# Two transformer blocks on one core: norms that put their token scale to the products' results, squares added on GpSimd, and expert tiles gated two ahead

## The chip, the cores and the metric

The kernel runs on one core of one Trainium2 chip. The metric is the device time of one execution, in microseconds (us).

## The reference, cut to what matters

256 tokens with 2048 features pass through two blocks. Norms stand between all stages; each divides a token by the root of its mean square and multiplies by a gain per feature.

```python
def rms_norm(x, g):
    y = x * lax.rsqrt(jnp.mean(x * x, axis=-1, keepdims=True) + RMS_EPS)
    return y * g

# block 1
h = rmsnorm(x, norm_attn);  proj = h @ w_in            # 2048 -> 5796: three kinds of attention
x = x + concatenate([o_a, o_b, o_c]) @ w_out
h = rmsnorm(x, norm_mlp);   x = x + conv_ffn(h, w_up, conv_w, conv_b, w_down)   # 2 x 5632 wide
x = rmsnorm(x, norm_final)
# block 2
n = rms_norm(x, attn_norm)
c_q, c_kv, k_r, x_r, y_r, ga, gr = split(n @ w_in)
y_attn = mla(rms_norm(c_q, q_norm) @ w_uq, rms_norm(c_kv, kv_norm) @ w_ukv, k_r)
y_rnn = rglru(conv(x_r)) * gelu(y_r) @ w_rnn_o
x = x + (sigmoid(ga) * y_attn + sigmoid(gr) * y_rnn) @ w_out
x = x + peer_ffn(rms_norm(x, ffn_norm))                # 16384 experts, 128 a token
gate = sigmoid(rms_norm(x, ple_norm) @ w_ple_gate)
out = rms_norm(x + gate * (p @ w_ple_proj), final_norm)
```

The experts are computed densely: gelu of the products with all of peer_u, then times a gate that is zero but for the chosen experts, then the products with all of peer_v.

## The kernel before

Activations lie transposed: XT holds 16 tiles of 128 features by 256 tokens. Weights come from HBM in pieces of up to 128 x 1024 fp32. Each piece is split into a high half (ACT, line 1389: a copy rounded to fp32r) and a low half (DVE, line 1626: piece minus high half), and each product is three fp32r matmuls: high x high, high x low, low x high (THREE). The activations are split likewise; H is the pair of halves of the normalised activations.

A list of steps is written out by hand and each engine's program walks it in order, doing its own share of each step and waiting on semaphores; so the order of steps is the order of each engine's queue, SP's and POOL's too. `linT` (line 183) is a product of one 128-column weight tile: for 16 feature tiles two pieces, 48 matmuls of 256 columns, then an `evac` step that takes the result from PSUM. `linN` gives results with tokens on partitions. `place_loads` (line 980) puts loads and splits into the list: five raw buffers, four pairs of halves; a split is placed at the end of a piece, into the halves freed one piece earlier, so three pieces lie split ahead of PE.

A norm (`rmsnorm`, line 244) squares each tile on ACT (line 1398), sums over features by an fp32 product with ones on PE (line 1132, step "sq"), makes the inverse root of 128 x 256 broadcast values (lines 1634, 1402, 1637), multiplies each tile by gain and inverse on DVE (line 1645), copies the high half on ACT (line 1406) and subtracts on DVE (line 1650). Products that read the norm wait for these tiles. Where a norm follows a loop of residual products (w_out, w_down, w_out_2, w_ple_gate), the squares of tile n - 1 stand in the list behind product n. Between stages a `fence` makes every engine wait for the others.

Stages in order of time: norm_attn and projections of block 1, attention woven with products, w_out (until about 657 us); norm_mlp, w_up with a convolution of three taps (evac "up", lines 1331 and 1557) and w_down; norm_final and attn_norm_2, one after the other; latent products, q_norm and kv_norm, 16 recurrences woven with attention (about 1466 to 1930); gates, w_attn_o, w_rnn_o, w_out_2; ffn_norm_2, peer queries, 128 products with peer_u (evac "gelu", line 1375) with the choice of experts on DVE beside them (about 2413 to 3243); the values loop (until about 4118); merging, ple_norm_2, embeddings, w_ple_gate (until 4274); final_norm_2.

In the values loop (line 916) expert tile e is multiplied by its gates on DVE (line 1901), copied to a high half on ACT (line 1490), its low half made on DVE (line 1904), and then two pieces of peer_v are multiplied with it, 24 matmuls of 512 columns (line 1282) into all eight PSUM banks. `gated_in` loads four tiles and their gates on POOL's queue, two groups ahead, into three slots. The tile's step stands directly ahead of its products.

## Time and profile before

| what | us |
|---|---|
| median of 3 runs | 4283.63 |
| lowest, highest | 4281.67, 4290.39 |
| the profiled execution's own time | 4290.85 |
| its span, first to last instruction | 4289.1 |
| busy in it: PE, DVE, ACT, POOL | 4006.9, 2422.8, 1881.7, 529.8 |
| mean granted TensorE clock, as a share of full speed | 0.975 |

Engines: PE is the matmul engine (PEld its weight loads), DVE VectorE, ACT ScalarE, POOL GpSimd, SP SyncE, which issues most DMAs. In the views a row names line, engine, operation, output <- inputs. In brackets stands the idle time of that engine directly before, and what ended it. Matmuls overlap, so the busy time of PE contains tails, and the distance of two starts says more than a duration.

### The profile page before, as it was taken

Reading aid. Unit: us, or ns where it says so; the run is one execution under the profiler, and the core shown is the slowest. Engines: PE = TensorE matmul, PEld = TensorE weight load, DVE = VectorE, ACT = ScalarE, POOL = GpSimd, SP = SyncE. Lnnn points to the kernel's source line nnn. Section 1 sums busy time; section 2 is a strip of 40 time slices with the busy share of each in tenths; the row PEclk is TensorE's granted clock in tenths of the full one; section 3 lists DMA queues with packets and bytes.
Section 4 is the critical chain, followed back from the end, with each engine's and each line's share of the span. In section 5 each row is a group of like instructions: output and inputs, shape, how many; then the busy total and the mean of one; then the engine's idle time right before and its main releaser. Section 6 shows DMA issues by size and latency. Waiting matters only on the chain.

```text
span 4289.1 us, 66799 instructions
## 1 busy us (share of the span) xinstructions
PE 4006.9 (93%) x28456; PEld 3693.4 (86%) x28456; DVE 2422.8 (56%) x4045; ACT 1881.7 (44%) x2769; POOL 529.8 (12%) x357
## 2 busy tenths in 40 slices
PE   7999999999999889989999999999998888888887
PEld 6886889999999889879999999999996666666667
DVE  3454466666666667775555677774444444444454
ACT  3333345444444456654444455554443333333343
POOL 0000000000000000000000188887000000000000
PEclk8898999999999999999999999999999999999999
DMA  4432346666665444445666588888765666666533
GB/s 143 152 124 77 97 131 203 209 219 224 208 188 175 133 131 137 145 134 174 184 185 181 168 194 203 206 200 213 232 203 180 195 193 196 196 193 195 184 118 111
DMA packets 266409, 743.44 MB, mean 173 GB/s; under 512 B 60478, under 2 KB 87518, under 8 KB 265983
## 3 DMA queue, kind: packets, MB, share of 16 engines
q1 hardware_dynamic: 215422, 688.69, 51.9%
q0 software_dynamic: 50688, 50.49, 5.8%
q8 instruction: 223, 3.65, 0.4%
q14 instruction: 76, 0.61, 0.0%
HBM read 703.23 MB, written 35.83 MB: 172 GB/s over the span
## 4 chain that ended last, share of the span: by engine, by line
PE 75%; DVE 11%; ACT 7%; issue 2%; DMA 0%; ACTq 0%; SPq 0%; DVEq 0%
PE ps L1109 59%; PE ps L1282 9%; DVE spl L1626 4%; ACT sph L1389 4%; PE ps L1118 2%; PE ps L1207 1%; DVE t L1904 1%; PE ps L1132 1%; ACT t L1490 1%; PE ps L1235 1%; DVE t L1901 1%; DVE t L1645 1%; PE ps L1217 1%; DVE t L1819 1%; DVE hcat L1650 0%
## 5 line engine op out<-in xcount | busy, mean ns | idle before, releaser
L1109 PE MATMUL ps<-hcat,sph 128*128 128x256 f32 x11968 | 2205.1, 287 | 49.6 <-DVE spl L1626 18.2
L1626 DVE TENSOR_TENSOR spl<-raw,sph 128x1024 fp32r<-128x1024 f32 (+2 forms) x1292 | 1532.6, 1192 | 1246.7 <-ACT sph L1389 1240.3
L1109 PEld LDWEIGHTS ps<-hcat,sph 128*128 128x128 f32 x11968 | 1885.0, 194 | 76.3 <-DVE hcat L1650 28.1
L1389 ACT ACTIVATE sph<-raw 128x1024 fp32r<-128x1024 f32 (+2 forms) x1292 | 1319.2, 1027 | 1108.7 <-PE ps L1109 701.6
L1109 PE MATMUL ps<-hcat,spl 128*128 128x256 f32 x5984 | 1702.7, 285 | 0.0
L1109 PEld LDWEIGHTS ps<-hcat,spl 128*128 128x128 f32 x5984 | 1158.3, 194 | 0.0
L1282 PE MATMUL ps<-sph,t 128*128 128x512 f32 x2048 | 678.7, 402 | 125.7 <-DVE t L1904 125.7
L1950 POOL DMA_INDIRECT gates_scratch<-t x256 | 463.6, 1811 | 1349.1 <-ACT sph L1389 1268.8
L1109 PE MATMUL ps<-t,sph 128*128 128x256 f32 x3360 | 609.9, 283 | 9.1 <-DVE spl L1626 6.5
L1282 PEld LDWEIGHTS ps<-sph,t 128*128 128x128 f32 x2048 | 385.5, 188 | 268.0 <-DVE t L1904 181.1
L1109 PEld LDWEIGHTS ps<-t,sph 128*128 128x128 f32 x3360 | 519.3, 189 | 14.2 <-DVE spl L1626 7.7
L1109 PE MATMUL ps<-t,spl 128*128 128x256 f32 x1680 | 470.7, 280 | 0.0
L1282 PE MATMUL ps<-spl,t 128*128 128x512 f32 x1024 | 405.3, 396 | 0.0
L1109 PEld LDWEIGHTS ps<-t,spl 128*128 128x128 f32 x1680 | 317.6, 189 | 0.0
L1282 PEld LDWEIGHTS ps<-spl,t 128*128 128x128 f32 x1024 | 193.0, 188 | 41.0
L1960 POOL DMA_DIRECT2D t<-park_scratch x32 | 24.0, 752 | 995.2 <-DVE t L1901 989.6
L1490 ACT ACTIVATE t<-t 128x256 fp32r<-128x256 f32 x128 | 53.2, 416 | 207.4 <-DVE t L1901 207.4
L1435 ACT ACTIVATE t<-t 128x128 f32<-128x128 f32 (+1 forms) x120 | 54.4, 454 | 192.2 <-DVE t L1743 163.2
L1375 ACT ACTIVATE t<-ps 128x256 f32<-128x256 f32 x128 | 49.3, 385 | 200.2 <-PE ps L1109 200.1
L1557 DVE SCALAR_TENSOR_TENSOR t<-ps,vec,t 128x255 f32<-128x255 f32 (+1 forms) x176 | 84.9, 482 | 60.2 <-ACT t L1331 55.1
L1331 ACT ACTIVATE t<-ps,vec 128x256 f32<-128x256 f32 x88 | 49.7, 564 | 120.9 <-PE ps L1109 120.9
L1207 PE MATMUL ps<-t 64*128 64x128 f32 (+3 forms) x304 | 90.6, 388 | 8.5 <-DVE t L1738 8.5
(216 smaller groups left out, 2256.1 us busy)
## 6 DMA issues: line engine op xcount, KB each, us to landing
raw<-in_u_dense SPq DMA_DIRECT2D x256, 512.0 KB, 4.6
raw<-in_peer_v SPq DMA_DIRECT2D x256, 512.0 KB, 3.8
raw<-in_w_up SPq DMA_DIRECT2D x176, 512.0 KB, 4.5
raw<-in_w_down SPq DMA_DIRECT2D x80, 512.0 KB, 4.2
raw<-in_w_in SPq DMA_DIRECT2D x52, 512.0 KB, 3.8
gates_scratch<-t POOLq DMA_DIRECT2D x32, 512.0 KB, 2.9
raw<-in_w_xr SPq DMA_DIRECT2D x32, 512.0 KB, 5.1
raw<-in_w_yr SPq DMA_DIRECT2D x32, 512.0 KB, 3.7
```

What stands on the lines that cost most here:

```text
L1109: ins = e.matmul(o, lhsT=a[c][:, j * 128:(j + 1) * 128], rhs=L["x"][d][:, n, :], start=k0 + j + c + d == 0, stop=k0 + j == last and c == 1)
L1118: ins = e.matmul(o, lhsT=L["x"][c][:, n, i * 128:(i + 1) * 128], rhs=a[d][:, j * w:(j + 1) * w], start=n + c + d == 0, stop=n == last and ...
L1207: ins = e.matmul(u["s"][:, 0:nk], lhsT=l, rhs=m, start=j == 0, stop=j == len(u["qk"]) - 1)
L1282: ins = e.matmul(bank[4 * i + 2 * half + cb].ap, lhsT=c[x][:, i * 128:(i + 1) * 128], rhs=v[y][:, 512 * cb:512 * cb + 512], start=n + x + ...
L1331: e.activation(L["buf"], o, ACT.Identity, bias=vcol("conv_b", n), scale=vcol("conv_w", n)).then_inc(*A.up(("cv", L["id"])))
L1375: e.activation(L["dst"], o, ACT.Gelu_apprx_tanh).then_inc(*A.up(ev))
L1389: e.activation(spl_ap[p["spl"]][0][:, 0:p["n"]], raw_ap[p["raw"]][:, 0:p["n"]], ACT.Copy).then_inc(*A.up(("hi", s[1])))
L1435: e.activation(b, b, ACT.Exp, bias=c[:, 3:4], scale=scale, accum_out=c[:, 4 + n:5 + n]).then_inc(*A.up(("e", job["id"], n)))
L1490: e.activation(o[0], t, ACT.Copy).then_inc(*A.up(("ch", n)))
L1557: e.scalar_tensor_tensor(out=L["buf"][:, j:S], in0=o[:, 0:S - j], scalar=vcol("conv_w", 88 * j + n), in1=L["buf"][:, j:S], op0=ALU.mult, o ...
L1626: e.tensor_tensor(l[:, 0:p["n"]], raw_ap[p["raw"]][:, 0:p["n"]], h[:, 0:p["n"]].bitcast(fp32), ALU.subtract).then_inc(*V.up(("lo", s[1])))
L1950: e.indirect_dma_start(out=D["gates_flat"], out_offset=bass.IndirectOffsetOnAxis(ap=epos[:, i, c:c + 1], axis=0), in_=gat[:, i, c:c + 1], ...
```

## The change

A norm no longer multiplies its tiles by the inverse root. `prepare` makes, for each tile as it becomes ready, the high half of tile x gain on ACT ("high"), its square on ACT, and the low half by one DVE operation ("low", tile x gain - high); the squares are added up on GpSimd in one 128 x 256 tile. `scale` puts off two steps by one piece each: "stat" (sums over features by four small products, inverse root of 128 x 2 values) and "spread" (a diagonal of the scales, times ones on PE, copied to a 128 x 256 tile R). Each product that reads the norm has its result multiplied by R on DVE, or by a scalar per token where tokens lie on partitions, before what was done with it; products that ACT took from PSUM (q, up, xr, yr, gates, gelu, half of the copies) are now taken by DVE, and ACT works in SBUF. The taps of a convolution and the gated unit come one piece later. norm_final and attn_norm_2 become one step with two sums of squares; XT itself is normalised tile by tile among the latent products ("x1"). At the end, tiles are finished 12 on DVE and 4 on GpSimd. The toe products, which make the attention's bias rows, follow the first product; vec is loaded ahead of x. Four attention tiles are split into HX, a buffer of their own, so that H is free for the next norm's tiles during the last part of w_out. The gated step of expert e + 2 stands between the two halves of expert e. The diff, cut:

```diff
+    soon = []
+
+    def later(ticks, do):
+        soon.append([ticks, do])
+
+    def tick():
+        due = [x for x in soon if x[0] <= 1]
+        for x in soon:
+            x[0] -= 1
+        soon[:] = [x for x in soon if x not in due]
+        for x in due:
+            x[1]()
+
+    def flush():
+        while soon:
+            tick()
...
+            tick()
...
+    def prenorm(gain, src, nkt, pair, free=(), R=None, twice=None):
+        n = norms[0]
+        norms[0] += 1
+        return {"id": new(), "gain": gain, "src": src, "nkt": nkt, "pair": pair, "free": list(free), "late": [],
...
+    def low(N, most=0):
+        while len(N["late"]) > most:
+            step("low", N, N["late"].pop(0))
+
+    def prepare(N, k, key):
+        step("high", N, k, key)
+        for c in range(2 if N["twice"] else 1):
+            b, before = None, list(total_free[0]) if c == 0 else N["twice"][2]
+            if k:
+                b = SQ.next()
+                before = list(b.free)
+                b.free = [("sqp", N["id"], k, c)]
+            step("sq", N, k, c, key, b and b.ap, before)
+        if N["pair"]:
+            N["late"].append(k)
+        N["keys"].append(("hl", N["id"], k))
+        low(N, 1)
+
+    def scale(N):
+        low(N)
+        total_free[0] = [("rb", N["id"])]
+
+        def sums():
+            s = PS.next()
+            step("stat", N, s.ap, list(s.free))
+            s.free = [("R", N["id"])]
+            later(1, lambda: step("spread", N, s.ap))
+        later(1, sums)
+        return N
...
+    for k in range(16):
+        prepare(N1, k, xt[k])
+    ht = scale(N1)["keys"]
...
+    go(to_q(30, 0))
+    for v in range(4):
+        s = PP.next()
+        step("toe", v, s.ap, list(s.free))
+        s.free = [("toe_sb", v)]
+    for j in range(1, 6):
...
+    hx = al(8 * S, f32r).rearrange("p (k c t) -> p k c t", c=2, t=S)
+    HX = hx[:, :, 0, :], hx[:, :, 1, :]
...
+        into, k = (HX, tile - 6) if 6 <= tile < 10 else (H, tile)
+        step("halves", ("os", tile), into, k, oT[:, tile, :], [ot[tile]] + h_free)
...
+    step("mark", "w_out_1")
+    N2 = prenorm("norm_mlp", XT, 16, H, [("P", "w_out_1")])
     for n in range(16):
-        go(residual([D["w_out"][n, :, 768:1280]], H, os_, n, (6, 7, 8, 9)))
+        go(residual([D["w_out"][n, :, 768:1280]], HX, os_[6:10], n))
         if n:
-            sq(sums, xt[n - 1])
+            prepare(N2, n - 1, xt[n - 1])
+    prepare(N2, 15, xt[15])
+    h2 = scale(N2)["keys"]
     fence()
     st.close()
...
+    step("mark", "ups")
+    N4 = prenorm("gfa", XT, 16, H, [("P", "ups")], twice=("norm_final", RT, [("V", "ups")]))
+    down(*before, N4)
+    prepare(N4, 15, xt[15])
+    n4 = scale(N4)["keys"]
     step("fence", "block2")
     st.close()
...
+    def gated(e):
+        if e < 128:
+            if e % 4 == 0:
+                gated_in(e // 4 + 2)
+            b, t, c = group[e // 4], CB.next(), CQ.next()
+            step("gated", e, [x[:, e % 4, :] for x in b.ap], t.ap, list(t.free), c.ap, list(c.free))
+            b.free = [("gm", e)]
+            t.free = [("c", e)]
+            ready[e] = c
+
+    gated(0)
+    gated(1)
     for e in range(128):
...
-        if e % 4 == 0:
-            gated_in(e // 4 + 2)
-        b, t, c = group[e // 4], CB.next(), CQ.next()
-        step("gated", e, [x[:, e % 4, :] for x in b.ap], t.ap, list(t.free), c.ap, list(c.free))
-        b.free = [("gm", e)]
-        t.free = [("c", e)]
         for half in range(2):
             p = piece(D["peer_v"][128 * e:128 * e + 128, COLS * half:COLS * half + COLS])
             step("take", p)
-            step("values", e, half, p, c.ap, before if e == 0 else [])
+            step("values", e, half, p, ready[e].ap, before if e == 0 else [])
             step("give", p)
-        c.free = [("used", p)]
+            if half == 0:
+                ready[e].free = [("used", p + 1)]
+                gated(e + 2)
     for half in range(2):
...
+        e.dma_start(vec[:, :], D["vec"]).then_inc(*vec_in.up(("vec",), 16))
...
+            elif k == "stat":
+                _, N, ps, before = s
+                q.wait_ge(*done(("ones",)))
+                for x in before:
+                    q.wait_ge(*done(x))
+                sums = [total] + ([N["twice"][1]] if N["twice"] else [])
+                for c, t in enumerate(sums):
+                    q.wait_ge(*done(("sqp", N["id"], N["nkt"] - 1, c)))
+                    for i in range(2):
+                        ins = e.matmul(ps[:, 2 * c + i:2 * c + i + 1], lhsT=t[:, i * 128:(i + 1) * 128],
+                                       rhs=ones[:, 0:1], start=True, stop=True)
+                ins.then_inc(*P.up(("ss", N["id"])))
+            elif k == "spread":
+                _, N, ps = s
+                if N["twice"]:
+                    q.wait_ge(*done(("dg1", N["id"])))
+                    e.matmul(ps[:, 0:S], lhsT=ones[:, :], rhs=N["R"], start=True, stop=True).then_inc(*P.up(("rb1", N["id"])))
+                    q.wait_ge(*done(("R1", N["id"])))
+                q.wait_ge(*done(("dg", N["id"])))
+                e.matmul(ps[:, S:2 * S], lhsT=ones[:, :], rhs=total, start=True, stop=True).then_inc(*P.up(("rb", N["id"])))
             elif k == "toe":
...
             elif kind == "gelu":
-                q.wait_ge(*done(L["end"][i]))
-                for x in L["after"]:
-                    q.wait_ge(*done(x))
-                e.activation(L["dst"], o, ACT.Gelu_apprx_tanh).then_inc(*A.up(ev))
+                q.wait_ge(*done(("sc", L["id"], 0)))
+                e.activation(L["dst"], L["dst"], ACT.Gelu_apprx_tanh).then_inc(*A.up(ev))
...
+            elif k == "high":
+                _, N, n, key = s
+                q.wait_ge(*done(("vec",)))
+                q.wait_ge(*done(key))
+                for x in N["free"]:
+                    q.wait_ge(*done(x))
+                if N["pair"]:
+                    e.activation(N["pair"][0][:, n, :], N["src"][:, n, :], ACT.Copy, scale=gain_of(N, n)
...
+            elif kind == "gelu":
+                q.wait_ge(*done(L["end"][i]))
+                q.wait_ge(*done(("R", N["id"])))
+                for x in L["after"]:
+                    q.wait_ge(*done(x))
+                e.tensor_tensor(L["dst"], o, N["R"], ALU.mult).then_inc(*V.up(("sc", L["id"], 0)))
...
+            elif k == "low":
+                _, N, n = s
+                q.wait_ge(*done(("hh", N["id"], n)))
+                e.scalar_tensor_tensor(out=N["pair"][1][:, n, :], in0=N["src"][:, n, :], scalar=gain_of(N, n),
+                                       in1=N["pair"][0][:, n, :].bitcast(fp32), op0=ALU.mult, op1=ALU.subtract
+                                       ).then_inc(*V.up(("hl", N["id"], n)))
...
+                r, id_, size = N["rn"], N["id"], 1.0 / (128 * N["nkt"])
+                q.wait_ge(*done(("ss", id_)))
+                q.wait_ge(*done(("cst",)))
+                e.tensor_scalar(r[:, 0:2], ps[:, 0:2], size, 1e-6, ALU.mult, ALU.add).then_inc(*V.up(("dev", id_)))
+                q.wait_ge(*done(("sd", id_)))
+                e.reciprocal(r[:, 0:2], r[:, 0:2]).then_inc(*V.up(("rn", id_)))
+                q.wait_ge(*V.now())
...
+                for i in range(2):
+                    e.tensor_scalar(total[:, i * 128:(i + 1) * 128], cc("ident"), r[:, i:i + 1], None, ALU.mult
+                                    ).then_inc(*V.up(("dg", id_)))
...
+                q.wait_ge(*done(("rb", N["id"])))
+                e.tensor_copy(N["R"], ps[:, S:2 * S]).then_inc(*V.up(("R", N["id"])))
...
+            elif k == "x1":
+                n = s[1]
+                q.wait_ge(*done(("R1", N4["id"])))
+                e.scalar_tensor_tensor(out=XT[:, n, :], in0=XT[:, n, :], scalar=vcol("norm_final", n), in1=N4["R1"],
+                                       op0=ALU.mult, op1=ALU.mult).then_inc(*V.up(("x1", n)))
...
+            elif k == "sq" and s[2]:
+                _, N, n, c, key, b, before = s
+                into = N["twice"][1] if c else total
+                q.wait_ge(*done(("sqa", N["id"], n, c)))
+                if n > 1:
+                    q.wait_ge(*done(("sqp", N["id"], n - 1, c)))
+                e.tensor_tensor(into, into, b, ALU.add).then_inc(*G.up(("sqp", N["id"], n, c)))
+            elif k == "finish" and s[2] == "G":
+                n = s[1]
+                q.wait_ge(*done(("R", N7["id"])))
+                q.wait_ge(*done(("hh", N7["id"], n)))
+                e.tensor_tensor(fin[:, n, :], fin[:, n, :], N7["R"], ALU.mult).then_inc(*G.up(("fin", n)))
```

## Rows read from the trace of the kernel before

**Rows 1.** The page, part 1: busy us of each engine, share of the span, instructions.
```profile
PE 4006.9 (93%) x28456; PEld 3693.4 (86%) x28456; DVE 2422.8 (56%) x4045; ACT 1881.7 (44%) x2769; POOL 529.8 (12%) x357
```

**Rows 2.** Stretches: length, busy us (instructions) of each engine, clock, DMA share, GB/s.
```profile
core 0: us, PE busy (x) PEld busy (x) DVE busy (x) ACT busy (x) POOL busy (x), PEclk, DMA share, GB/s
1405.60:1409.00 3.40, 3.40 (x17) 3.28 (x15) 1.83 (x4) 1.43 (x3) 0.00 (x0) 0.50 0.43 105
1600.00:1930.00 330.00, 304.45 (x2286) 284.83 (x2284) 240.73 (x503) 201.53 (x361) 0.00 (x0) 0.97 0.46 141
2500.00:2900.00 400.00, 400.00 (x3341) 400.00 (x3340) 286.05 (x664) 205.41 (x272) 341.76 (x188) 1.00 0.86 202
3300.00:4100.00 800.00, 691.58 (x2832) 522.81 (x2832) 378.86 (x472) 286.39 (x355) 41.71 (x56) 1.00 0.61 192
```

**Rows 3.** Who waited for whom: us in total, times, longest us.
```profile
PE ps L1282 <- DVE t L1904: 125.7, 128, 9.2
PE ps L1109 <- DVE hcat L1650: 18.1, 4, 4.6
```

**Rows 4.** Timeline of the values loop: start us, us, what, idle before it, releaser.
```profile
3260.19 0.50 PE L1282 MATMUL ps<-sph,t 128*128 128x512 f32 x1 [0.92 <-DVE t L1904]
3265.59 0.42 DVE L1901 TENSOR_TENSOR t<-t 128x256 f32<-128x256 f32 x1
3266.49 0.42 DVE L1904 TENSOR_TENSOR t<-t 128x256 fp32r<-128x256 f32 x1 [0.48 <-ACT t L1490]
3266.97 0.50 PE L1282 MATMUL ps<-sph,t 128*128 128x512 f32 x1 [0.92 <-DVE t L1904]
3267.53 0.63 PE L1282 MATMUL ps<-sph,t 128*128 128x512 f32 x2
3270.33 0.63 PE L1282 MATMUL ps<-sph,t 128*128 128x512 f32 x2
```

**Rows 5.** Timeline of the start: the first squares, and the first products.
```profile
4.53 1.90 ACT L1398 ACTIVATE t<-XT 128x256 f32<-128x256 f32 x5 [2.52 <-DMA XT<-in_xT]
44.24 0.80 PE L1109 MATMUL ps<-hcat,sph 128*128 128x256 f32 x2 [16.22 <-DVE spl L1626]
```

**Rows 6.** Timeline between the attention products and the feed-forward block.
```profile
657.29 0.42 DVE L1553 TENSOR_TENSOR XT<-ps,XT 128x256 f32<-128x256 f32 x1
657.86 0.95 POOL L1934 MEMSET t<- 128x1024 f32 x1 [657.41 <-DVE XT L1553]
663.54 0.80 PE L1109 MATMUL ps<-hcat,sph 128*128 128x256 f32 x2 [4.50 <-DVE hcat L1650]
674.91 0.55 ACT L1331 ACTIVATE t<-ps,vec 128x256 f32<-128x256 f32 x1
```

**Rows 7.** Timeline between the two blocks: last residual, first copy of the second.
```profile
1435.02 0.42 DVE L1553 TENSOR_TENSOR XT<-ps,XT 128x256 f32<-128x256 f32 x1
1466.48 0.36 ACT L1337 ACTIVATE t<-ps 128x256 f32<-128x256 f32 x1
```

**Rows 8.** Timeline of the w_out loop on PE: two squares' products.
```profile
632.48 0.59 PE L1132 MATMUL ps<-sqs,ones 128*128 128x256 f32 x2
634.34 0.59 PE L1132 MATMUL ps<-sqs,ones 128*128 128x256 f32 x2
```

**Rows 9.** Timeline of the w_ple_gate loop on PE: two squares' products.
```profile
4260.23 0.70 PE L1132 MATMUL ps<-sqs,ones 128*128 128x256 f32 x2 [0.78 <-ACT sqs L1398]
4267.45 0.70 PE L1132 MATMUL ps<-sqs,ones 128*128 128x256 f32 x2 [0.78 <-ACT sqs L1398]
```

**Rows 10.** Timeline of PE among the recurrences: the squares of q_norm.
```profile
1544.57 5.01 PE L1132 MATMUL ps<-t,ones 128*128 128x256 f32 x12 [6.72 <-ACT t L1398]
```

**Rows 11.** Groups by line and shape: count, busy us, mean ns, idle before.
```profile
L1626 DVE TENSOR_TENSOR spl<-raw,sph 128x512 fp32r<-128x512 f32 x48 | 32.6, 690 | 10.3 <-ACT sph L1389 10.1
L1645 DVE SCALAR_TENSOR_TENSOR t<-XT,vec,nrm 128x256 f32<-128x256 f32 x96 | 43.8, 478 | 0.2
L1389 ACT ACTIVATE sph<-raw 128x512 fp32r<-128x512 f32 x48 | 30.0, 625 | 26.2 <-PE ps L1109 26.2
```

More of the change, by code:

```diff
@@ L293, in program @@
     gts = al(72).rearrange("p (i c) -> p i c", i=2)
-    bias = tiles(al(24 * S))
+    bias1 = tiles(al(12 * S))
     ots = al(16 * S)
@@ L818, in program @@
     ppT = [al(S) for _ in range(2)]
-    NT = Ring([Slot(pq[:, i, :]) for i in range(5)])
-    t_n5 = rmsnorm(XT, "ffn_norm_2", 16, xt, NT, pair=H, sums=sums)
     step("load_sk")
-    step("mark", "pq")
     tpq = [None] * 16
```

496 lines of the change are left out of this document (258 added, 238 removed).

## The prediction, made before the changed kernel was run

> **What bounds the kernel now.** Read the page's busy times first, then the stretches, then the waits, then the timeline at each place where PE waits. PE is busy 93% of the span [rows 1], so at most 282 us are idle by that count, and they are not spread evenly. In the u_dense stage PE is busy for all of 400 us at a granted clock of 1.00, 0.120 us for each of 3341 matmuls; in the values stage it is busy 691.58 of 800 us at the same clock [rows 2]. The waits name that loss: PE waited 125.7 us, 128 times, for DVE's line 1904, the low half of a gated tile; and four times 4.5 us for the first normalised tile of a norm [rows 3]. The rest is work that PE does for the norms (fp32 products of squares) and the slow first product behind each norm. So three things are to be priced: the values loop, the places where a norm stands between two stages, and what is loaded onto DVE in exchange.
>
> **1. Gated tiles two ahead.** In the values loop one expert takes 3266.97 - 3260.19 = 6.78 us. DVE's first gated product starts at 3265.59, its low half ends at 3266.91, and PE starts 0.06 us later, after 0.92 us of idle [rows 4]: the tile is made when PE has nothing else. With no wait the pitch inside an expert counts: twelve matmuls from 3267.53 to 3270.33, 0.233 us each [rows 4], so 24 take 5.60 us. The saving is 1.18 x 127 = 149 us. It is more than the idle 0.92 x 127 = 117, as the busy time contains the tail of a last matmul that nothing overlaps. What is late next: splits would have to feed two pieces in 5.60 us; DVE has 378.86 busy us in 800 and ACT 286.39 [rows 2], that is 3.2 and 2.4 us an expert. The DMA rate would rise from 192 to 192 x 6.78 / 5.60 = 232 GB/s, at a share of 0.61 x 1.21 = 0.74, under the 0.86 of the u_dense stage [rows 2]. The new order also moves POOL's loads of parked groups two tiles ahead; the slot they wait for is that of a tile already gated, and the data is used eight tiles later, so I cost that at nothing. In front of the first tile two gelu passes now lie in a row (DVE, then ACT): +0.5 us, within rounding. **-149 us.**
>
> **2. The start.** Now the first squares start at 4.53 and the first product at 44.24 [rows 5]. After, ACT copies with the gain and squares, 32 passes of 0.38 to 0.42 us, some 13 us; vec is loaded ahead of x, +1 us; then one split, 1.05 on ACT and 1.2 on DVE (nearly twice [rows 11]). First product near 21: -23 us. In exchange the four toe products, which lay in the idle start, come behind the first product, and the second needs the bank whose scaled copy waits for the statistic: two scaled copies and two bias copies of 0.42 to 0.55 us in turn with PE, +4 (0 to 6), statistic and spreading +1. SP stores toe after nine weight loads instead of before them; its readers come much later. **-18 us** (-14 to -21).
>
> **3. Four places where a norm divides two stages.** From the last w_out product (its residual starts at 657.29) to the end of the first w_up product (its evacuation at 674.91) pass 17.6 us [rows 6], of which a product of 48 matmuls needs 48 x 0.120 = 5.7: 11.9 us are lost, in idle and in the pace at which DVE hands out tiles. After, PE waits at the fence for the last tile alone: residual 0.42, copy 0.42, square 0.40, add 0.7, hand-overs 0.3: 2.3 us; statistic and spreading about 1 us of PE; and a stretch at the lower clock, such as 1405.6 to 1409 where half the clock is granted for 3.4 us [rows 2], 1.7 us. Lost then 5.0, gained 6.9. The chain of the statistic (DVE, ACT's square root, DVE, two 128x128 products with the identity) holds DVE and ACT some 2 us with the next splits queued behind; PE has three pieces ready, 3 x 24 x 0.120 = 8.6 us, so that is hidden. Ahead of ffn_norm_2 and ple_norm_2 PE waits likewise [rows 3]: 6.5 and 7. Between the blocks it is two norms: 1466.48 - 1435.02 = 31.5 us [rows 7], 25.7 lost. After: fence 3.3 (two squares), the twofold statistic with a copy between its two spreading products 5 us of PE's time, clock 2.5: 10.8, gained 15. **-35 us** (-25 to -40).
>
> **4. Squares off PE.** In a loop where PE sets the pace they cost what the period has over the products: from 632.48 to 634.34 is 1.86 us for 12 matmuls [rows 8], so 0.42. In w_out_2 all of it returns, -6. In the last passes of w_out DVE has split 0.69, residual 0.42, low half 0.48 [rows 6, 11] = 1.59 us against PE's 1.44, so 1.65 with hand-overs: -3. In the last of w_down there are two squares, ACT has 0.63 + 0.42 + 0.40 + 0.42 = 1.87 [rows 11]: 0. In the w_ple_gate loop the period is 7.22 us with 0.78 of idle [rows 9], since PE waits for a square queued behind the sigmoid; after, 5.75: -1.47 x 15 = -22. Among the recurrences PE waits 6.72 us for the squares of q_norm and again for kv_norm's, as ACT's queue stands behind a recurrence [rows 10]; both go, with ten squares and the lower clock behind them, but the next split is about 2 us late there: -17. **-48 us** (-38 to -52).
>
> **5. Scaling on DVE.** Every product's result now passes DVE once, 0.42 us as in [rows 6]. In u_dense 70 products in 400 us add 29 to DVE's 286 [rows 2], 79% busy; PE's 8.6 us of ready pieces hide it, so 0 (to +15 if the cover is gone). It adds a second hand-over, DVE before ACT, and behind DVE's wait stand splits that need the same matmuls' end anyway. In the attention stage of block 2 PE is not full, 304.45 of 330 us, with DVE 240.73 [rows 2], as recurrences hold DVE; scaling adds some 0.4 us x 50, and each recurrence starts 0.5 later: +8 (0 to 15). In block 1 q passes go from ACT to DVE, +3. **+11 us** (0 to +30).
>
> **6. Adds on GpSimd.** The trace shows none. The nearest row is its memset of 1024 columns, 0.95 us [rows 6]: a quarter of that, 0.24, from below; three streams in place of one, 0.7, from above, which I take. The Trainium skill (GPSIMD Engine Reference, Elementwise — side-by-side cycle accounting) gives 4497 ns for 2048 columns, an estimate of 0.56 here; by it the sum would be lower by 1 us. Hidden in each loop above, unless DVE is held up (rival B, 0 to +28): I take **+6**, near the end that no row contradicts.
>
> At the end the chain of the last norm gains the reciprocal of 256 columns and loses an extra copy, an add, and the scaling: 0 (0 to 3).
>
> **Sum:** -149 - 18 - 35 - 48 + 11 + 6 = -233. The profiled execution took 4290.85 us, its span 4289.1, so 4058; it lies 7.2 above the median of the runs, 4283.63, so by that **4050 us**.
>
> **Rivals.** *A: the values loop stops at its busy time*, 0.864 x 6.78 = 5.86 us an expert [rows 2], because something other than the gated tile sets it (a split, a bank): 32 us less, 4082. Against: the pitch in [rows 4]. *B: an add on GpSimd and a DVE operation with two SBUF inputs exclude each other.* Then in the last w_down loop the split, the low half and two adds stand in a row, 0.69 + 0.48 + 1.4 = 2.57 against 1.84 now, +12; in w_out 1.87 against 1.65, +3.5; at the start 1.18 against 0.82 a tile, +6; in merging +4; at the end +3: 28, 22 more than counted, 4072. No row here has both at once. It is a rule of the Trainium skill (SBUF — State Buffer, SBUF: two separate sides: the shared port pair is an exclusive lock), and speaks against this change. *C, slower than before: DVE's scaling holds up the splits at each product.* Some 360 products get a new pass; if PE waited for DVE's 0.42 and ACT's 0.42 behind it each time, 302 us more, 4350. It decides from 0.65 us a product; u_dense, with 0 us idle, has the cover, the block 2 attention hasn't. *D: the tiles ahead don't help*, as the two tiles' slots or group loads make PE wait as long: no 149, 4199.
>
> **How the numbers follow.** Forecast 0.57, A 0.12, B 0.24, C 0.03, D 0.04. The range takes in A and B and the bounds of the terms: below, all terms at their good ends give 4050 - 6 - 3 - 5 - 4 - 11 = 4021; above, A or B with 10 to 15 us of DVE: 4095. A change within 0.2% of the time is about what a measurement can't tell from none. Only C is slower: faster 0.96, same 0.01, slower 0.03.
>
> **What would show it.** Values: a period near 5.6 us and PE's wait for the gated tile gone; a period near 5.9 or a wait for a split is A. First product at 21 us. No fp32 square products on PE; a first product behind each fence of about 6 us. The w_ple_gate period 5.75. In B, adds far longer than 0.7 us or low halves longer than 0.48 where they meet. In C, new idle of PE in u_dense and w_up behind the split. I am wrong if the values loop keeps 6.78, or if u_dense loses more than 20 us.

## The result: 4119.8 us, a gain of 167 us where 233 were forecast

The changed kernel takes 4119.84 us (median of four runs, 4113.68 to 4125.31) beside 4287.01 for the kernel before on the same chip: a ratio of 0.9611, interval 0.9589 to 0.9632. The direction was right; the time lies 70 us above the forecast of 4050 and 25 us above the range. The profiled execution took 4115.08 us (span 4113.2), so the two profiles are 175.8 us apart where the sum said 233 (the last section says where most of the 8.6 us between 175.8 and the medians' 167.2 lie).

The page of the changed kernel, part 1, answers [rows 1]: PE has 78 us less to do and DVE 110 more.

```profile
PE 3928.4 (96%) x28266; PEld 3664.7 (89%) x28266; DVE 2532.6 (62%) x4344; ACT 1877.4 (46%) x2731; POOL 610.1 (15%) x474
```

**Where the time came from and went.** Both kernels read the same 1292 weight pieces in the same order, so the start of ACT's high-half copy of the k-th piece (line 1389 before, 1471 after) is a clock that runs through both traces. The table is worked out from these starts, in us; a copy runs some three pieces ahead of PE, so the borders between stages are rough.

```
piece, what follows it                   before    after  after-before   change up to next row   forecast
   0  block 1, start                      41.9     20.0      -21.9        +8.3   (-13.6 in all)   -18
  40  attention of block 1, w_out        193.9    180.3      -13.6        -7.9                      0
 144  border to the feed-forward block   647.6    626.1      -21.5        -8.7                     -7
 150  w_up, w_down                       674.0    643.8      -30.2       +42.0                      0
 405  border between the blocks         1404.6   1416.4      +11.8       -13.4                    -15
 424  latents, q_norm, kv_norm          1468.9   1467.3       -1.6       -10.3                    -17
 456  recurrences, attention            1591.8   1580.0      -11.9       +24.3                     +8
 560  gates, w_out_2, ffn_norm_2        1947.1   1959.5      +12.4       -12.7                    -12.5
 720  peer queries, u_dense             2421.2   2420.9       -0.3         0.0                      0
1000  values                            3233.9   3233.6       -0.3      -147.7                   -149
1256  ple_norm_2, w_ple_gate, end       4110.7   3962.7     -148.0       -27.9                    -29
      (end of the span)                 4289.1   4113.2     -175.9
```

The forecast's adds on GpSimd, +6, have no row of their own. Two rows carry the miss: the feed-forward block loses 42 us that had been costed at nothing, the recurrences 24 in place of 8.

Stretches of the changed kernel (columns as in [rows 2]), the first of them in the w_up products; then, of the kernel before, w_up and the recurrences:

```profile
705.00:770.00 65.00, 60.60 (x487) 58.58 (x486) 40.68 (x61) 29.47 (x41) 2.66 (x5) 1.00 0.66 204
1580.00:1943.60 363.60, 318.70 (x2335) 297.80 (x2335) 267.61 (x568) 206.22 (x358) 0.00 (x0) 0.95 0.43 132
2500.00:2900.00 400.00, 400.00 (x3341) 400.00 (x3340) 310.39 (x730) 206.75 (x272) 337.76 (x198) 1.00 0.86 202
3300.00:3900.00 600.00, 600.00 (x2573) 483.04 (x2572) 344.12 (x429) 260.10 (x322) 40.21 (x54) 1.00 0.74 235
```

```profile
720.00:785.00 65.00, 65.00 (x544) 65.00 (x544) 42.63 (x57) 32.52 (x44) 2.66 (x5) 1.00 0.73 233
1591.80:1930.80 339.00, 310.70 (x2334) 290.92 (x2335) 248.85 (x516) 208.43 (x374) 0.00 (x0) 0.97 0.46 142
```

In the values PE is now busy for all of 600 us. In w_up it was full, and is so no longer, though DVE has 40.68 us of 65 to do and ACT 29.47: neither engine is full. Who waited for whom in the changed kernel (us in total, times, longest) says what has come in:

```profile
PE ps L1192 <- DVE spl L1749: 52.2, 37, 22.5
...
PE ps L1376 <- DVE t L2067: 9.1, 1, 9.1
```

```profile
ACT t L1459 <- DVE t L1693: 261.8, 128, 3.1
ACT t L1423 <- DVE t L1671: 192.3, 88, 3.1
...
ACT t L1450 <- DVE t L1671: 36.3, 16, 3.2
ACT t L1444 <- DVE t L1671: 35.9, 16, 6.5
```

The wait for the gated tile has gone from 128 times to one (line 2067). New is that ACT waits for DVE's scaling: at each of 128 u_dense products (line 1693), 88 of w_up and 32 of x_r and y_r (line 1671).

The timeline of DVE and then of ACT in w_up, over one pair of products (96 matmuls, for which PE needs 96 x 0.120 = 11.52 us), shows what this does:

```profile
710.72 1.22 DVE L1749 TENSOR_TENSOR spl<-raw,sph 128x1024 fp32r<-128x1024 f32 x1 [0.52 <-ACT sph L1471]
711.86 0.42 DVE L1671 TENSOR_TENSOR t<-ps,rt 128x256 f32<-128x256 f32 x1
713.90 1.23 DVE L1749 TENSOR_TENSOR spl<-raw,sph 128x1024 fp32r<-128x1024 f32 x1 [1.62 <-ACT sph L1471]
715.04 1.00 DVE L1760 SCALAR_TENSOR_TENSOR t<-t,vec 128x255 f32<-128x255 f32 x2
...
719.12 1.22 DVE L1749 TENSOR_TENSOR spl<-raw,sph 128x1024 fp32r<-128x1024 f32 x1 [1.62 <-ACT sph L1471]
...
721.75 0.43 DVE L1942 TENSOR_TENSOR t<-t 128x256 f32<-128x256 f32 x1 [0.48 <-ACT t L1550]
...
723.61 1.22 DVE L1749 TENSOR_TENSOR spl<-raw,sph 128x1024 fp32r<-128x1024 f32 x1 [0.52 <-ACT sph L1471]
```

```profile
712.32 0.60 ACT L1423 ACTIVATE t<-t,vec 128x256 f32<-128x256 f32 x1 [1.63 <-DVE t L1671]
712.82 1.99 ACT L1471 ACTIVATE sph<-raw 128x1024 fp32r<-128x1024 f32 x2
717.54 0.60 ACT L1423 ACTIVATE t<-t,vec 128x256 f32<-128x256 f32 x1 [2.73 <-DVE t L1671]
718.05 1.04 ACT L1471 ACTIVATE sph<-raw 128x1024 fp32r<-128x1024 f32 x1
721.30 0.42 ACT L1550 ACTIVATE t<-t 128x256 f32<-128x256 f32 x1 [2.20 <-DVE t L1760]
722.21 0.42 ACT L1508 ACTIVATE t<-t 128x256 fp32r<-128x256 f32 x1 [0.49 <-DVE t L1942]
722.53 1.04 ACT L1471 ACTIVATE sph<-raw 128x1024 fp32r<-128x1024 f32 x1
```

And of PE, its waits in this stretch:

```profile
712.00 0.51 PE L1192 MATMUL ps<-hcat,sph 128*128 128x256 f32 x2 [0.81 <-DVE spl L1749]
...
724.88 0.50 PE L1192 MATMUL ps<-hcat,sph 128*128 128x256 f32 x2 [0.81 <-DVE spl L1749]
```

Read them crosswise: the split on DVE, then the scaling behind it (711.86), then ACT's first tap (712.32), then ACT's next high half (712.82), for which DVE's next split waits 1.62 us (713.90). Each engine waits for the other in turn, also behind the second product: taps, gelu (721.30), product (721.75), its high half (722.21), the next piece's high half (722.53), split (723.61). The pattern returns after 723.61 - 710.72 = 12.89 us, 1.37 more than PE needs; PE waits 0.81 us for a split at 712.00 and at 724.88. Once the three ready pieces are used up, this ring of hand-overs is the pace.

### The profile page after: what moved, and what is told of

Same layout as the page of the kernel before. It is cut to its first block, busy times and chain, and to the rows that moved or that the text cites. A ratio compares the mean times of both kernels' runs of the same rounds, so it can differ in the third digit from the quotient of the medians.

```text
span 4113.2 us, 67140 instructions
## 1 busy us (share of the span) xinstructions
PE 3928.4 (96%) x28266; PEld 3664.7 (89%) x28266; DVE 2532.6 (62%) x4344; ACT 1877.4 (46%) x2731; POOL 610.1 (15%) x474
## 4 chain that ended last, share of the span: by engine, by line
PE 76%; DVE 14%; ACT 6%; issue 2%; POOL 1%; DMA 0%; SPq 0%; DVEq 0%; ACTq 0%; POOLq 0%
PE ps L1192 51%; PE ps L1376 17%; DVE spl L1749 6%; ACT sph L1471 4%; PE ps L1201 2%; DVE t L1760 2%; PE ps L1301 1%; PE ps L1329 1%; DVE t L1671 1%; DVE t L1982 1%; PE ps L1311 1%; PE ps L1253 1%; POOL total L2102 1%; DVE t L1942 0%; ACT t L1550 0%
## 5 line engine op out<-in xcount | busy, mean ns | idle before, releaser
L1192 PE MATMUL ps<-hcat,sph 128*128 128x256 f32 x11840 | 2175.8, 286 | 64.7 <-DVE spl L1749 37.1
L1192 PE MATMUL ps<-t,sph 128*128 128x256 f32 x3488 | 633.7, 284 | 32.2 <-DVE spl L1749 15.1
L1376 PE MATMUL ps<-sph,t 128*128 128x512 f32 x2048 | 646.2, 397 | 9.1 <-DVE t L2067 9.1
L1192 PEld LDWEIGHTS ps<-t,sph 128*128 128x128 f32 x3488 | 542.1, 191 | 40.0 <-DVE spl L1749 19.9
L1192 PE MATMUL ps<-t,spl 128*128 128x256 f32 x1744 | 493.2, 283 | 0.0
L2125 POOL DMA_INDIRECT gates_scratch<-t x256 | 439.4, 1716 | 124.2 <-issue 76.4
L2102 POOL TENSOR_TENSOR total<-total,sqs 128x256 f32<-128x256 f32 x98 | 88.3, 901 | 1961.7 <-ACT sqs L1496 1957.8
L1459 ACT ACTIVATE t<-t 128x256 f32<-128x256 f32 x128 | 53.4, 417 | 261.8 <-DVE t L1693 261.8
L1423 ACT ACTIVATE t<-t,vec 128x256 f32<-128x256 f32 x88 | 52.9, 602 | 192.3 <-DVE t L1671 192.3
L1760 DVE SCALAR_TENSOR_TENSOR t<-t,vec 128x255 f32<-128x255 f32 (+2 forms) x224 | 107.6, 481 | 8.3 <-ACT t L1423 4.0
```

Of the source, the lines that this page charges most:

```text
L1192: ins = e.matmul(o, lhsT=a[c][:, j * 128:(j + 1) * 128], rhs=L["x"][d][:, n, :], start=k0 + j + c + d == 0, stop=k0 + j == last and c == 1)
L1376: ins = e.matmul(bank[4 * i + 2 * half + cb].ap, lhsT=c[x][:, i * 128:(i + 1) * 128], rhs=v[y][:, 512 * cb:512 * cb + 512], start=n + x + ...
L1423: e.activation(L["buf"], L["u"], ACT.Identity, bias=vcol("conv_b", n), scale=vcol("conv_w", n)).then_inc(*A.up(("cv", L["id"])))
L1459: e.activation(L["dst"], L["dst"], ACT.Gelu_apprx_tanh).then_inc(*A.up(ev))
L1760: e.scalar_tensor_tensor(out=b[:, j:S], in0=L["u"][:, 0:S - j], scalar=w, in1=b[:, j:S], op0=ALU.mult, op1=ALU.add).then_inc(*V.up(("ev", ...
L2102: e.tensor_tensor(into, into, b, ALU.add).then_inc(*G.up(("sqp", N["id"], n, c)))
```

## The experiments

All are the changed kernel with the edit told, but for one that starts from the kernel before. Each run's median stands behind its heading, to be read against the changed kernel's 4119.8. The runs were made in several rounds, in which the kernel before took 4287 to 4292 us, and the changed kernel's own four runs lie 12 us apart; so a difference of a few us between two medians says little, and what an edit did in its stage is taken from the pieces' clock.

### One place in ACT's queue, in w_up (4072.9)

ACT's first tap goes from the product's end into the step "taps", one piece later.

```diff
-            elif kind == "up":
+            elif k == "taps" and s[1]["kind"] == "up":
+                L, n = s[1], s[1]["n"]
                 q.wait_ge(*done(("sc", L["id"], 0)))
...
                 e.activation(L["buf"], L["u"], ACT.Identity, bias=vcol("conv_b", n), scale=vcol("conv_w", n)
```

> The changed kernel, with one step moved: in the w_up products ACT's first tap of the convolution (0.60 us, line 1423) stands one piece later, in front of DVE's other taps, and no longer directly behind DVE's scaling. Base: the changed kernel, median 4119.8. Theory 'chain': in w_up ACT and DVE wait for each other in turn (split on ACT, split on DVE, scaling, first tap, next split, taps, gelu, product, high half), 12.88 us for a pair of products for which PE needs 11.52; taking scaling and first tap out of this chain saves 2 x 0.95 us, so PE sets the pace: period 11.5, some 30 us of the 35 lost in the feed-forward block come back, about 4088. Rival 'load': DVE simply has too much to do since it scales each result; an order of ACT's queue changes nothing: period 12.9, 4120.

47 us came back: ratio to the kernel before 0.9504 (0.9485 to 0.9523). By the pieces' clock the feed-forward block now costs 3.1 us more than before the change, not 42, so 38.9 us came back in the block itself. With the same passes on DVE, PE is full again (stretch), and ACT's high halves wait for PE to give buffers back, as they should, not for DVE (timeline of ACT):

```profile
690.00:755.00 65.00, 65.00 (x544) 65.00 (x543) 46.09 (x67) 34.09 (x45) 3.20 (x6) 1.00 0.73 229
```

```profile
692.05 0.60 ACT L1474 ACTIVATE t<-t,vec 128x256 f32<-128x256 f32 x1 [0.35 <-DVE t L1672]
693.51 1.06 ACT L1464 ACTIVATE sph<-raw 128x1024 fp32r<-128x1024 f32 x1 [0.87 <-PE ps L1192]
696.39 1.06 ACT L1464 ACTIVATE sph<-raw 128x1024 fp32r<-128x1024 f32 x1 [1.82 <-PE ps L1192]
```

DVE makes the same passes in both kernels, so its load is ruled out as the cause here. ACT's wait for the scaling fell from 192.3 us to 27.2 (who waited for whom):

```profile
ACT t L1474 <- DVE t L1672: 27.2, 44, 2.6
```

More came back in the block than the 30 us expected, as PE's waits ahead of w_down, five of 1.7 us, went too.

### The gated unit later (4076.6), and both (4072.5)

```diff
-        later(1, joined)
+        later(2, joined)
...
+            later(1, cut)
```

> The changed kernel, with another step moved: the gated unit's gelu and product stand one piece behind the taps, and the high and low half of the result one more piece later; the first tap stays where it is. Chain: gelu, product and high half, 1.2 us of waiting in turn, leave the chain of 12.88: about 11.7 a pair, 4092. Load: no change, 4120.

> The changed kernel with the first tap one piece later, gelu and product one, halves another piece later, and without the emptying of the postponed steps ahead of each w_down but the last (there PE waits 1.7 us five times). Chain: nothing in w_up waits in turn, period 11.52 for a pair, and the feed-forward block takes what it took before the change: 35 to 39 us less than the changed kernel, 4081 to 4085. Load: 4112 at most (1.7 x 5 back).

Here gelu and product come one piece behind the taps, the halves one more. Opening the ring at this place does the same (0.9509), and both together no more than one (0.9501): once PE sets the pace, there is nothing left to win. Both expectations lay some 10 to 15 us too high; 7 us of that come from taking the block's loss as 35 us, where the pieces' clock has 42, and the rest isn't accounted for.

### The recurrences: ACT's tap (4108.8), the scaling left out (4088.3), the passes kept (4089.3)

The first moves ACT's first tap of x_r as above. The second lets ACT and DVE read x_r and y_r from PSUM:

```diff
-                q.wait_ge(*done(("sc", L["id"], 0)))
+                q.wait_ge(*done(L["end"][i]))
...
-                e.activation(L["xc"], L["u"], ACT.Identity, bias=vcol("conv_b_2", n), scale=vcol("conv_w_2", 48 + n)
+                e.activation(L["xc"], o, ACT.Identity, bias=vcol("conv_b_2", n), scale=vcol("conv_w_2", 48 + n)
```

The third adds, at the place of the scaling, a DVE pass that nobody waits for:

```diff
+                e.tensor_tensor(L["u"], N["R"], N["R"], ALU.mult)
```

> The changed kernel with one step moved in the attention stage of block 2: in the x_r products of the 16 recurrences ACT's first tap (line 1444) stands one piece later, in front of DVE's other taps, not directly behind DVE's scaling. Base: the changed kernel, median 4119.8; from the first piece behind kv_norm's start to the end of the stage it takes 24 us longer than the kernel before (by the splits' times, 1580.0 to 1959.5 against 1591.8 to 1947.1). Theory 'order': as in w_up, splits stand behind an ACT instruction that waits for DVE's scaling; 13 recurrences get 0.5 to 1 us each back, 4107 to 4113. Rival 'load': DVE, held by recurrences for 7 us at a time, carries 26 more scalings of 0.42 us, half of 28 copies that ACT did, and 8 more passes of the rotated parts, 20 us in all, and nothing hides them; the order of ACT's queue gives nothing, 4120.

> The changed kernel with the scaling of the x_r and y_r products left out (their results are not multiplied by the norm's scale; ACT and DVE read them from PSUM as in the kernel before, taps at the product's end). 32 passes of 0.42 us of DVE and 32 hand-overs fewer, of which 26 in the 24 us. Order: the hand-overs are what costs, so most of the 24 us go, some 18: 4102. Load: 26 x 0.42 = 11 us, 4109. If neither xr nor yr matters: 4120.

> As the kernel without the scaling of x_r and y_r (their results stay without the norm's scale; ACT reads them from PSUM and waits for no pass of DVE), but DVE still makes a pass of the same length (128x256, two operands in SBUF, 0.42 us) at the place where the scaling stood, whose result nobody reads. Base: that kernel, 4088.3; the changed kernel, 4119.8 (25 us apart in their profiles). Load: the passes' own time is what costs: 11 us and more return, 4100 to 4110. Wait: the time was ACT's waiting for the scaling, with splits behind it: 4088 to 4094.

By the pieces' clock, between pieces 440 and 560 the tap gave 11.6 us, leaving the scaling out 27.3, and keeping the passes without the wait 25.4. So 32 passes of DVE cost next to nothing: what is lost hangs on the order, 11.6 us of it on the one wait that the first run moves. Without the scaling the recurrences take 341.9 us, nearly the 339.0 of the kernel before again, where the changed kernel has 363.6 (rows above):

```profile
1573.10:1915.00 341.90, 309.64 (x2336) 289.16 (x2334) 255.67 (x537) 203.52 (x356) 0.00 (x0) 0.98 0.44 141
```

The granted clock was 0.97 before, 0.95 in the changed kernel with its longer waits of PE, 0.98 here. In the two kernels that read PSUM, DVE's taps also stand at the product's end again; how much of the 16 us beyond ACT's tap is y_r's wait and how much the later taps wasn't told apart.

### Half of the copies back on ACT (4111.9)

```diff
+            elif kind == "copy" and L.get("eng") == "A":
+                e.activation(L["dst"], o, ACT.Copy)
```

> The changed kernel with half of the copies of the latent, query and key products back on ACT, as in the kernel before, and there without the norm's scale (left out for these). 16 passes of 0.42 us fewer on DVE among the heads' products. Load: 14 x 0.42 = 6 us back, 4114. Order: the copies wait for nothing but their product on either engine, so 0 to 2, 4118 to 4120.

4.2 us between pieces 440 and 560, where 6 or 0 to 2 were expected: it decides nothing. The median's 8 us contain about 3 at the start (see the last section).

### Both taps late (4063.6), and three orders that were to be better

> The changed kernel with ACT's first tap one piece later both in w_up and in the x_r products: the two edits that gave 47 and 11 us alone. If they are independent places: 4119.8 - 47 - 11 = 4062. If the feed-forward block's lateness had hidden some of the other: more than 4066.

The two places are independent: by the pieces' clock 38.9 us come back between pieces 150 and 405 and 11.7 between 440 and 560, as in the two runs alone (38.9 and 11.6). The ratio to the kernel before is 0.9481 (0.9465 to 0.9497). This version beats both kernels and leaves nothing of the computation out.

```diff
-        step("rec", j, sr.ap, rw.ap, got[0], got[1], s.ap, list(s.free), sr_free)
+        later(1, rec)
...
+                if kind == "yr":
+                    later(1, lambda: step("yrest", L))
```

> As the kernel with both first taps late, and in each recurrence what follows the scaling of the y_r product (ACT's square, tanh, three DVE passes) and the recurrence itself one piece later. Reason: in the changed kernel PE waits in the attention stage and ahead of it for the recurrences' own products (line 1338) behind DVE's taps, now late: 2.7, 2.3, 1.9, 4.6, 1.7 and 3.2 us. If that is what is left: 8 to 15 us less than with both taps late, 4047 to 4054. Rival: DVE's time in the stage is the limit, 267.6 busy of 363.6 us with waits of its own, and the order gives nothing, 4062; a recurrence that ends later may hold its buffers longer and make the next wait, 4066.

It took 4081.9, 18 us more than with both taps late. The waits for the recurrences' own products are nearly gone, but PE now waits for the copies of the heads' short products (first both taps late, then this run):

```profile
PE ps L1192 <- DVE t L1688: 12.9, 6, 3.2
```

```profile
PE ps L1200 <- DVE t L1688: 38.8, 8, 7.7
```

What y_r's scaling and the recurrence put on DVE holds it for some 7 us; one piece later these lie ahead of products that need DVE at once.

```diff
+            if first:
+                tick()
+                step("evac", L, 0)
             step("give", p)
```

Here the evacuation of up, x_r and y_r stands ahead of the split that is due at the product's end ("give").

> The changed kernel with the evacuation of w_up, x_r and y_r products (DVE's scaling, ACT's first tap or square) ahead of the split that falls due at the product's end, in place of behind it; taps, gated unit and recurrence where the change has them. ACT then waits for one pass of 0.42 us, not for the split on both engines before it. If what costs is the split standing between: as much as with both first taps late, 56 us less than the changed kernel's 4119.8, and more in the recurrences, where y_r's square gains as well: 4050 to 4064. If any wait of ACT for DVE costs: 4090 or more.

> Both first taps one piece later (4063.6), and y_r's scaling and square ahead of the split at the product's end. Of the 27 us that leaving out the scaling of x_r and y_r gave, 12 came back with the tap alone; the other 13 to 15 should be y_r's: 4049 to 4052. If y_r's wait is not what is left: 4063.

Both missed: 4117.8, of which w_up gave 17.6 us back (pieces 150 to 405) and the recurrences lost 15.6 (440 to 560), and 4083.9, 20 worse than with both taps late. The split that falls due at a product's end needs halves that were given back one piece earlier; behind the evacuation it waits for this product's end, and then for the whole chain. In w_up with the scaling first, ACT still waited 2.7 and 0.8 us in turn at the tap, and both high halves came behind it; in the recurrences ACT's square, DVE's passes and the tanh now all stand ahead of the split. So it isn't enough to shorten ACT's wait: what waits for another engine has to stand where no due split is behind it.

### The adds left out (4107.7), and on DVE (4137.7)

```diff
+                if n < N["nkt"] - 1:
+                    at["sqp", N["id"], n, c] = done(("sqa", N["id"], n, c))
+                    continue
```

> The changed kernel with the adds of squares on GpSimd left out but for the last of each norm (so the statistics leave out most of the squares); all else as it was. Theory 'exclusion' (a GpSimd add and a DVE operation that reads two SBUF operands hold each other up, as the 512-column splits of 1.22 us beside an add against 0.69 elsewhere say): the loop of w_out's last part goes from 2.03 to about 1.66 us a product and the last w_down from 2.02 to 1.87, 5 + 2 us; the waits of PE at the boundaries lose what the adds trail behind: 1 us, 3 (twofold) and 1, the start 3; together some 15 us, 4105. Rival 'hidden': adds run beside the rest and only the last one is waited for: 3 us, 4117.

> The changed kernel with the adds of squares on DVE behind the low halves, 0.42 us each, in place of GpSimd. Exclusion: a GpSimd add takes DVE's time anyway (512-column split 0.797 us in the mean beside adds, 0.687 without; low half 0.652 and 0.478), so little changes: w_out's period 2.0 us as before; in the last w_down with two adds a tile 0.69 + 0.41 + 0.48 + 0.84 = 2.42 against 2.02, +5, and the boundaries lose the trail of slow adds, -4; 4116 to 4124. Hidden: adds on GpSimd cost DVE nothing, so 47 us more of DVE's time in places where it sets the pace cost 15 us or more, 4135.

The groups by shape (count, busy us, mean ns), first of the changed kernel, then without the adds:

```profile
L1767 DVE SCALAR_TENSOR_TENSOR hcat<-XT,vec,hcat 128x256 fp32r<-128x256 f32 x64 | 40.3, 652 | 4.0 <-ACT hcat L1482 3.9
L1749 DVE TENSOR_TENSOR spl<-raw,sph 128x512 fp32r<-128x512 f32 x48 | 38.2, 797 | 4.2 <-ACT sph L1471 3.9
L2102 POOL TENSOR_TENSOR total<-total,sqs 128x256 f32<-128x256 f32 x98 | 88.3, 901 | 1961.7 <-ACT sqs L1496 1957.8
```

```profile
L1767 DVE SCALAR_TENSOR_TENSOR hcat<-XT,vec,hcat 128x256 fp32r<-128x256 f32 x64 | 30.2, 478 | 6.9 <-ACT hcat L1482 6.9
L1749 DVE TENSOR_TENSOR spl<-raw,sph 128x512 fp32r<-128x512 f32 x48 | 33.0, 687 | 6.0 <-ACT sph L1471 5.6
```

A low half takes 652 ns where adds run and 478 where none do, a 512-column split 797 and 687; in the last w_down, where both engines are always at it, such a split takes 1.22 us. They do hold each other up. In that loop (changed kernel, the rows of POOL and DVE alone):

```profile
1435.58 1.18 POOL L2102 TENSOR_TENSOR total<-total,sqs 128x256 f32<-128x256 f32 x1
1436.42 0.62 DVE L1767 SCALAR_TENSOR_TENSOR hcat<-XT,gfa,hcat 128x256 fp32r<-128x256 f32 x1
1436.72 0.92 POOL L2102 TENSOR_TENSOR rt<-rt,sqs 128x256 f32<-128x256 f32 x1
1436.97 1.22 DVE L1749 TENSOR_TENSOR spl<-raw,sph 128x512 fp32r<-128x512 f32 x1
1437.61 1.18 POOL L2102 TENSOR_TENSOR total<-total,sqs 128x256 f32<-128x256 f32 x1
1438.12 0.41 DVE L1665 TENSOR_TENSOR XT<-ps,XT 128x256 f32<-128x256 f32 x1
```

The ends (start plus duration) come one behind the other: add 1436.76, low half 1437.04, add 1437.64, split 1438.19, add 1438.79. The steps between them, 0.28, 0.60, 0.55 and 0.60, make up the period of 2.03 us, so these four run strictly in turn. The residual, which reads one of its operands from PSUM, takes its usual 0.41 us in the middle of an add. (The Trainium skill, SBUF — State Buffer, SBUF: two separate sides, has the shared port pair as an exclusive lock: the one that starts first has it for the whole instruction, and the other blocks. The trace agrees.) Leaving the adds out gives 9.6 us by the profiles, some 3 of which are the start's clock: 7. The expectation's 15 had w_out's loop as slower than it was: its period is 1.49 us in the changed kernel and 1.41 without the adds; only the last three products, where wider splits come in, take 2.0.

On DVE the same adds cost 18 us by the medians, 17 by the pieces' clock between pieces 405 and 440. That is the number of the rival 'hidden' (4135), but not its reason, as the rows above show the exclusion. In the last w_down the period goes from 2.03 to 3.19 us: ACT's squares, with its next high half behind them, wait 1.42 us each time for an add on DVE that frees their buffer, and DVE's split waits for that high half. It is a ring again. In this order GpSimd is the better place.

### Tiles ahead: alone (4137.7), and one in place of two (4121.1)

```diff
-    gated(1)
...
-                gated(e + 2)
+                gated(e + 1)
```

> The kernel before with one part of the change alone: expert tiles gated two ahead. Forecast of this part: -149, so 4287 - 149 = 4138, with a period of 5.60 us an expert. Rival 'gated tile not alone': part of the gain in the values loop needs ACT or DVE freed elsewhere; then the period stays near 5.86 us, 4170.

> The changed kernel with expert tiles gated one ahead in place of two. The tile's three steps (0.42, 0.42, 0.42 and two hand-overs of 0.06) stand behind the split that waits for the end of the expert's first piece, 1.04 + 1.15: ready some 3.6 us after that piece where the next expert starts 2.8 us after it. If steps and split stand in a row like this: about 0.8 us lost an expert, 100 us more, 4220. If ACT's and DVE's shares overlap (ACT copies the high half while DVE still splits): 5.6 to 5.8 us, 4120 to 4145, and one tile ahead were enough.

In the kernel before, tiles two ahead alone bring 4289.8 - 4137.7 = 152 us where 149 were forecast. In the changed kernel one tile ahead is as good as two (the values take 0.4 us more by the pieces' clock). The expectation had the split ahead of the tile wait for the end of the expert's first piece; it needs only the end of the piece before that, at which the expert starts. In the trace that split starts on ACT at 3500.54, the tile is ready at 3504.10, and the next expert starts 5.60 us after this one: 2.0 us are left.

## Why the prediction was wrong, and where it was right

**Right: the values.** From one gated product on DVE to the next the period is 3508.54 - 3502.94 = 5.60 us, as forecast from [rows 4]; -147.7 against -149. Rival A (5.86) and D are out.

```profile
3502.94 0.42 DVE L2064 TENSOR_TENSOR t<-t 128x256 f32<-128x256 f32 x1
...
3508.54 0.42 DVE L2064 TENSOR_TENSOR t<-t 128x256 f32<-128x256 f32 x1
```

**Right: the w_ple_gate loop** (5.75 forecast from [rows 9], 4094.96 - 4089.20 = 5.76), **w_out_2 with its norm** (-12.5, -12.7), u_dense (0, 0.0), the end.

```profile
4089.20 0.42 DVE L1699 TENSOR_TENSOR t<-ps,rt 128x256 f32<-128x256 f32 x1 [1.97 <-PE ps L1192]
...
4094.96 0.42 DVE L1699 TENSOR_TENSOR t<-ps,rt 128x256 f32<-128x256 f32 x1 [3.96 <-PE ps L1192]
```

**Right in sum, wrong in parts: the borders.** -8.7 and -13.4 against -7 and -15, but this is in part luck, since the waits at the fences that answer [rows 6, 7] were 4.3 and 9.3 us, not 2.3 and 3.3, and what made up for them is not shown:

```profile
637.91 0.76 PE L1192 MATMUL ps<-hcat,sph 128*128 128x256 f32 x2 [4.32 <-POOL total L2102]
```

```profile
1453.31 0.77 PE L1192 MATMUL ps<-hcat,sph 128*128 128x256 f32 x2 [9.34 <-POOL rt L2102]
```

The last releaser is an add, but it isn't the size: with the adds left out PE still waited 7.5 us at the second. There DVE is behind, as splits for the next stage's 1024-column pieces (1.23 us without the adds, 1.58 to 1.74 with them) enter the loop's last products. The first product came at 22.54 us (forecast 21); of the start's -18, -13.6 came, as the products of toe and statistics cost 8.3 where 5 were counted, 2.7 of it by the clock (last section).

**Wrong: term 5, scaling on DVE.** That is the step that failed. It priced each new pass by DVE's time, 0.42 us, set it against DVE's busy share and PE's 8.6 us of ready pieces, and so put nothing for the 88 w_up products, which the term doesn't name (w_up stands only in the sign of rival C, new idle of PE "in u_dense and w_up behind the split", and in w_up it came), and 8 us for the recurrences. The passes' time costs next to nothing in either place. What the change added there is a wait of ACT for DVE, with ACT's next high half queued behind it, in loops where DVE already waited for ACT: the sentence "behind DVE's wait stand splits that need the same matmuls' end anyway" looked at DVE's queue and not at ACT's. u_dense has the same hand-over, and ACT waits longest there (261.8 us), yet there the 0 held: its ring is split 1.15, scaling 0.45, gelu 0.42, high half 1.04, split 1.15, about 4.2 us by the starts and durations above (an estimate), under the 5.76 that PE needs for a product, and in the trace every second high half there still waits for PE, not for DVE (1.12 us at 2706.82). The loss is 42 / 88 = 0.48 us a product in w_up and, by the run without scaling, 27.3 / 32 = 0.85 in the recurrences, the later taps' part included. That is rival C's mechanism in two stages of three, in w_up at little more than half its price; it had been made one case for all 360 products at 0.84 us and given 0.03. A rival that is all or nothing over places with different queues is too coarse.

**Mis-sized: the squares of q_norm and kv_norm** (part of term 4): -10.3 against -17, as the recurrences woven with them lose by the same waits: with x_r's tap late the row is -15.2, without the scaling -19.9. **Adds on GpSimd:** +6 taken, 7 measured, 12 by the medians. Rival B's mechanism is real, and in the last w_down the operations do stand in a row as it said, but at a period of 2.03 us, not 2.57, since the durations of single instructions that B added up overlap at their ends (steps of 0.28 to 0.60 us above). Without the adds the period there is 1.63; in w_out it is 1.49 with them, where B had 1.87.

**What no term had:** -7.9 in the attention of block 1, which is best read as the clock's (last section).

## What to carry to other kernels

When an operation moves to another engine, look at what its reader has queued behind the new wait, not only at how long the operation takes: here the two stages with 120 new waits lost 66 us, though DVE and ACT were 63% and 45% busy in w_up, and moving two instructions by one place in a queue gave 51 us back by the pieces' clock (56 by the medians). Count the loop as a ring of hand-overs and compare its length with the pace of the bound engine; a buffer of three ready pieces hides a late one, but not a ring that is longer every time round.

## What the runs showed of the hardware that was not expected

Stretches at the lower of TensorE's two levels (1.2 GHz, half of full) come at places that shift between kernels that issue the same work there. In the same 16 us of the start (changed kernel, then both taps late), with PE at work since 22.5 us and busy for 15.69 us in both, the granted clock was 0.89 and 1.00: the one has a stretch at the lower level, the other none. The stretch is 3.4 us long and costs 1.5 us by the starts of the matmuls behind it:

```profile
28.00:44.00 16.00, 15.69 (x100) 12.77 (x99) 7.88 (x15) 4.34 (x5) 0.00 (x0) 0.89 0.42 139
```

```profile
28.00:44.00 16.00, 15.69 (x113) 12.81 (x113) 8.62 (x13) 4.92 (x5) 0.00 (x0) 1.00 0.46 157
```

The other 1.2 of the 2.7 us by which several variants gained at the start arise earlier, where no granted clock is on record: there the matmuls follow each other at 0.213 us until 28.0 us in the changed kernel and until 25.6 us with both taps late, and from then on at 0.120 us in both.

In the attention of block 1 the kernel before had 0.87, the changed kernel 0.96, and the kernel with x_r's tap late 0.89, though no instruction there differs between the last two:

```profile
405.00:525.00 120.00, 108.90 (x677) 93.19 (x678) 53.85 (x140) 41.98 (x93) 0.00 (x0) 0.87 0.34 107
```

```profile
405.00:525.00 120.00, 107.95 (x761) 95.92 (x761) 60.32 (x154) 44.08 (x98) 0.00 (x0) 0.96 0.34 112
```

```profile
405.00:525.00 120.00, 108.73 (x721) 97.48 (x721) 55.36 (x139) 41.61 (x92) 0.00 (x0) 0.89 0.31 103
```

Over this row of the table (pieces 40 to 144) eleven kernels, the changed one and ten of its variants, lie between -7.6 and -8.1 us against the kernel before. The three others with the same work there (x_r's tap late, one tile ahead, both taps late with y_r first) lie between -0.4 and -0.2. So the -7.9 us are best read as the clock's and not as a gain of the change, for which the forecast of 0 in this row holds, and they are about the 8.6 us by which the two profiles are further apart than the medians. Differences of up to 8 us between two single profiles are read stage by stage or not at all.
